# Two transformer blocks on one core: where ScalarE splits the next weights, and what stands around it

## What was changed

It has four parts. None changes what is computed, and TensorE's list of instructions stays as it is.

1. ScalarE's `group_and_slab` goes: the copy of one slab more at a group's end. The same copies are now made by `split_weights` of the next group, behind the stages in between (or by `split_weights` in `prep`).
2. VectorE's `prep(n)` of an HGRN2 head begins with `low_weights` for the slab behind hg's next, which had come with the next group, behind `prep`.
3. VectorE's running sum stands directly behind the logarithm, before `head_a(n-1)`.
4. `ssm_v2(2)` and `ssm_v2(3)` move from behind mx 5 to behind mz 4, after `ssm_sum(0)`.

```diff
@@ SSM_PIECES
-              ("mz", 3): ["c 3"], ("oh", 7): ["a 4"], ("mx", 5): ["b 4", "v2 0", "v2 1", "v2 2", "v2 3"],
-              ("mz", 4): ["c 4", "sum 0"], ("om", (0, 0)): ["v2 4"], ("om", (0, 1)): ["a 5"],
+              ("mz", 3): ["c 3"], ("oh", 7): ["a 4"], ("mx", 5): ["b 4", "v2 0", "v2 1"],
+              ("mz", 4): ["c 4", "sum 0", "v2 2", "v2 3"], ("om", (0, 0)): ["v2 4"], ("om", (0, 1)): ["a 5"],
@@ schedule()
         if h:
             put("hq", h, ("head_a", n - 1))
-        put("hq", h, ("prep_sum", n))
-        if h:
             put("hi", h, ("head_b", n - 1))
@@ ScalarE
-            def group_and_slab(g):
-                group(g)
-                split_until(min(SLABS, FIRST_UNIT[g + 1] // PER + SPL))
...
-            stages = {..., "group": group_and_slab, ...}
+            stages = {..., "group": group, ...}
@@ VectorE, prep(n) of an HGRN2 head
                 i = n - GLA_H
+                low_weights(GROUP_OF[("hg", i)] + 1)
                 dve.wait_ge(exp_ok, n + 1)
@@ VectorE (and its table of stages)
-            def prep_sum(n):
+            def prep_ln(n):
                 dve.wait_ge(sp_ok, n + 1)
                 link(V.tensor_tensor_scan(bc2, seg16, lf2, 0.0, ALU.mult, ALU.add))
```

More of the change, by code:

```diff
@@ L1226, in ssm_sum @@
                 f(r, r, ACT.Exp, scale=-0.5).then_inc(S["r"], 1)
-            stages = {"raw": raw, "raw_meta": raw_meta, "slab": lambda s: split_until(s + 1), "square": square, "norm": norm, "bounds": bounds, "group": group_and_slab, "prep": prep, "prep_ln": prep_ln, "prep_exp": prep_exp, "head_a": head_a, "head_b": head_b, "head_c": head_c,
+            stages = {"raw": raw, "raw_meta": raw_meta, "slab": lambda s: split_until(s + 1), "square": square, "norm": norm, "bounds": bounds, "group": group, "prep": prep, "prep_ln": prep_ln, "prep_exp": prep_exp, "head_a": head_a, "head_b": head_b, "head_c": head_c,
                       "head_d": head_d, "swa_v": swa_v, "swa_a": swa_a, "swa_b": swa_b, "ssm_dt": ssm_dt,
@@ L1742, in ssm_v2 @@
                                        op0=ALU.mult, op1=ALU.subtract).then_inc(tile_lo, 1)
-            stages = {"raw": raw, "raw_meta": raw_meta, "slab": lambda s: low_until(s + 1), "square": square, "norm": norm, "bounds": bounds, "second_start": second_start, "group": group, "prep": prep, "prep_sum": prep_sum, "head_a": head_a, "head_b": head_b,
+            stages = {"raw": raw, "raw_meta": raw_meta, "slab": lambda s: low_until(s + 1), "square": square, "norm": norm, "bounds": bounds, "second_start": second_start, "group": group, "prep": prep, "prep_ln": prep_ln, "head_a": head_a, "head_b": head_b,
                       "head_d": head_d, "swa_a": swa_a, "swa_c": swa_c, "ssm_dt": ssm_dt,
```

## The program it belongs to

```python
# second block, HGRN2: 8 heads of 128, in chunks
f = lb + (1.0 - lb) * sigmoid(f_pre);  k = 1.0 - f;  log_f = log(f);  qa = silu(q)
bcum = cumsum(log_f)                      # inside each chunk
q_dec = qa * exp(bcum);  k_inv = k * exp(-bcum)
scores = tril(q_dec @ k_inv^T);  o_intra = scores @ v
state = exp(blast) * state + k_end^T @ v; o_inter = q_dec @ state
out_a = rmsnorm(o_intra + o_inter) * norm_w * silu(g)

# second block, Mamba-2: 16 heads of 64 in 2 groups
xbc = silu(conv4(xbc));  y = y_diag + y_off + d_skip * x_in;  y = y * silu(z)
y = y * rsqrt(mean(y*y, per group) + eps) * norm_w       # out_b
h = h + concatenate([out_a, out_b]) @ w_out
h = h + (silu(gate) * val) @ w_down                      # gate, val = conv3(rmsnorm(h) @ w_up)
```

## Baseline

| | |
|---|---|
| time, median of 3 runs | 1829.56 us |
| the profiled execution's own time | 1829.56 us |
| its span, first to last instruction | 1827.8 us |
| busy PE / PEld | 1777.7 us (97%) / 1542.5 us (84%) |
| busy DVE / ACT / POOL | 1166.6 (64%) / 724.3 (40%) / 10.4 (1%) |
| mean granted clock of TensorE | 0.991 of full speed |
| DMA, mean over the span | 84 GB/s, 154.23 MB |

### Its profile

One profiled execution on the slowest core, in us unless ns is written; L12 is line 12 of the kernel. 1 busy time (PEld: TensorE's weight loads), 2 busy tenths in 40 slices (PEclk: granted clock), 3 DMA queues, 4 the chain that ended last, 5 costly groups with the idle time before them and its releaser, 6 DMA issues.

```text
span 1827.8 us, 27230 instructions
## 1 busy us (share of the span) xinstructions
PE 1777.7 (97%) x11004; PEld 1542.5 (84%) x11004; DVE 1166.6 (64%) x1798; ACT 724.3 (40%) x1097; POOL 10.4 (1%) x10
## 2 busy tenths in 40 slices
PE   7999999999999999999999999999999999999997
PEld 5777777778878888888998988999989999999885
DVE  5666556656567777633575665678688877777333
ACT  5333433332343333333545445443444533333221
POOL 0000000000000000000000000000000000000000
PEclk9999999999999999999999999999999999999999
DMA  5222222222233333233221122222222222233321
GB/s 194 81 71 79 81 81 82 80 81 93 92 89 96 92 95 101 94 96 100 71 77 63 59 66 63 70 65 64 70 70 69 78 89 91 93 93 93 104 92 58
DMA packets 44332, 154.23 MB, mean 84 GB/s; under 512 B 5792, under 2 KB 6048, under 8 KB 44208
## 3 DMA queue, kind: packets, MB, share of 16 engines
q1 hardware_dynamic: 44208, 152.50, 27.0%
HBM read 150.39 MB, written 2.10 MB: 83 GB/s over the span
## 4 chain that ended last, share of the span: by engine, by line
PE 78%; DVE 10%; ACT 5%; issue 2%; DVEq 2%; ACTq 2%; DMA 0%; POOL 0%; POOLq 0%; SPq 0%
PE ps L600 77%; ACT arena L904 3%; DVE arena L1255 3%; DVEq L1751 2%; ACTq L1235 2%; DVE w_lo L1252 2%; DVE arena L1262 2%; PE ps L604 1%; ACT L909 1%; ACT w_hi L904 1%; DVE arena L1258 1%; DVE arena L1269 1%; DVE arena L1643 0%; DVE u_lo L1446 0%; DMA w_raw<-weights 0%
## 5 line engine op out<-in xcount | busy, mean ns | idle before, releaser
L600 PE MATMUL ps<-u_hi,w_hi 128*128 128x264 f32 (+3 forms) x2376 | 652.5, 328 | 15.0 <-DVE w_lo L1252 9.8
L600 PE MATMUL ps<-u_hi,w_lo 128*128 128x264 f32 (+3 forms) x2376 | 643.9, 324 | 0.0
L600 PE MATMUL ps<-u_lo,w_hi 128*128 128x264 f32 (+3 forms) x2376 | 642.0, 324 | 0.0
L600 PEld LDWEIGHTS ps<-u_hi,w_hi 128*128 128x128 f32 (+1 forms) x2376 | 398.3, 190 | 60.8 <-issue 11.8
L1252 DVE TENSOR_TENSOR w_lo<-w_raw,w_hi 128x1024 fp32r<-128x1024 f32 x280 | 342.5, 1223 | 142.7 <-ACT w_hi L904 129.8
L600 PEld LDWEIGHTS ps<-u_hi,w_lo 128*128 128x128 f32 (+1 forms) x2376 | 397.2, 189 | 37.1 <-issue 2.3
L600 PEld LDWEIGHTS ps<-u_lo,w_hi 128*128 128x128 f32 (+1 forms) x2376 | 396.8, 189 | 36.2 <-issue 1.1
L904 ACT ACTIVATE w_hi<-w_raw 128x1024 fp32r<-128x1024 f32 x280 | 294.6, 1052 | 315.9 <-PE ps L600 310.2
L1262 DVE SCALAR_TENSOR_TENSOR ffn<-full,par,ffn 128x512 f32<-128x512 f32 (+2 forms) x176 | 132.3, 752 | 80.9 <-ACT ffn L904 77.7
L904 ACT ACTIVATE ffn<-full,par 128x512 f32<-128x512 f32 x88 | 67.7, 770 | 277.9 <-DVE full L1255 277.9
L904 ACT ACTIVATE arena<-arena 128x528 f32<-128x528 f32 (+10 forms) x189 | 96.5, 533 | 160.7 <-DVE arena L1262 63.7
(11 more groups left out here) (140 smaller groups left out, 1508.7 us busy)
## 6 DMA issues: line engine op xcount, KB each, us to landing
w_raw<-weights SPq DMA_DIRECT2D x280, 512.0 KB, 3.6
h_res<-xT SPq DMA_DIRECT2D x4, 512.0 KB, 7.0
outT<-h_res SPq DMA_DIRECT2D x8, 256.0 KB, 2.1
cst<-consts SPq DMA_DIRECT2D x1, 730.0 KB, 10.2
seg<-consts SPq DMA_DIRECT2D x1, 256.0 KB, 10.0
par<-params SPq DMA_DIRECT2D x1, 244.0 KB, 2.7
msk<-cmask SPq DMA_DIRECT2D x1, 128.0 KB, 10.6
h_res<-metaT SPq DMA_DIRECT2D x1, 64.0 KB, 10.0
```

Source lines behind the costliest of these rows:

```text
L600: return nc.tensor.matmul(out, lhsT, rhs, start=start, stop=stop)
```

## A guess before measuring

TensorE, 97% busy, was taken as the bound, changed only in its waits and the clock after them. Heads 29, GLA -3.4, Mamba-2 and om 24, clock 12 sum to 61.6 over 1829.56: 1891 us, range 1862 to 1910.

## Timing with the edit

Change in run time: +2.9%.

The changed kernel takes 1878.99 us, the median of 4 runs (1875.32 to 1896.21), the kernel before beside it 1829.68 us. The ratio is 1.029, 95% interval 1.022 to 1.035: slower by 49 us, inside the predicted range and 12 us under the forecast. The profiled execution took 1893.67 us, so this profile shows 15 us that the median doesn't have.

What follows compares the result with a forecast made beforehand.

Steps and rivals of the forecast that it cites:

- first block: GLA heads: a w_hi copy leaves the path, so TensorE's waits before cb go; -3.4 us.
- six heads: HGRN2 heads: TensorE's wait before head_b grows by 4.4 us in each, 26.5 us in all.
- om (0, 0) to the end of om: Norm pieces moved behind the root cost 6.4 us, stalls from mx 6 to mz 7 5.5, last om groups 3.3.
- `prep` is late: HGRN2 heads, VectorE: prep waits for a w_lo whose w_hi stands behind head_c's copies, and starts 5.6 us late.
- The chain of a head: From hg to head_b over ScalarE and VectorE: +4.4, -1.9 and +1.9 us, so head_b waits 5.9 us instead of 1.46.
- Where TensorE waits: HGRN2 heads: TensorE reaches head_b at the same time as before and takes the whole 5.9 us wait there.
- The clock: TensorE after its waits: 1.7 us per stretch at 1.2 GHz; 9 us in the heads, 3 in the Mamba-2 part.
- The Mamba-2 part: Late w_hi copies stall VectorE behind conv1 and gated squares, and om (0, 0) waits 10 us; 24 us in all.
- Only the heads pay: Rival: VectorE's idle time hides the Mamba-2 stalls, or the moved v2 finds its place; 1860 to 1870 us, chance 0.24.
- The cover holds: Rival: TensorE is the bound and its list is untouched, so nothing moves; 1826 to 1833 us, chance 0.03.
- The shorter ScalarE path wins: Rival: prep does not become late and dropped copies close the head_b waits; 1824 us, chance 0.05.
- It costs more: Rival: all 20 Mamba-2 stalls lie on the path, with two slow stretches a head; 1916 us, chance 0.06.

Runs made afterwards that it cites:

- second profile: The changed kernel run once more, unaltered, for another profile and more times; median 1878.4 us, the profiled run 1879.45 us.
- the run with the copy put back: The changed kernel with one extra w_hi copy put back on ScalarE, behind the group hg only; 1874.68 us, ratio 1.025.
- Part 2 alone: The kernel before with only the early w_lo at the start of the HGRN2 prep on VectorE; 1855.17 us, ratio 1.0148.
- the run without part 2: The changed kernel without the early w_lo at the start of the HGRN2 prep; 1844.23 us, ratio 1.0087.
- part 3 alone: The kernel before with only VectorE's running sum moved ahead of the mask and head_a; 1847.02 us, ratio 1.0102.
- third profile: The changed kernel run a third time, unaltered, for more times and a profile; median 1883.33 us, the profiled run 1874.59 us.
- part 1 alone: The kernel before with only ScalarE's extra w_hi copy behind each projection group left out; 1829.75 us, ratio 1.0003.

## Looking back

### Why the prediction came out as it did

The range held and the sign was right. The terms, in us, with the clock counted where it falls. Measured are the first profile and the second (1893.67 and 1879.45 us), from the starts of groups on TensorE:

| | predicted | first | second |
|---|---|---|---|
| first block | -3.4 | -4.9 | -4.7 |
| first HGRN2 head | 2.4, clock 2 | 2.7 | 3.0 |
| six heads | 26.5, clock 7 | 39.8 | 23.2 |
| last head to om (0, 0) | 8.9, clock 3 | 12.5 | 14.2 |
| om (0, 0) to the end of om | 6.4 + 5.5 + 3.3 | 13.1 | 13.2 |

The first block gains more than the three waits, which were 3.7 us. About 1 us of it is there at 59 us, ahead of the first of them, and at the same place the run with the copy put back, whose code is the same up to there, is 1.3 us behind the kernel before. So that part seems to be the start of the execution and not the change.

**`prep` is late.** 6.5 us behind the evacuation, a `w_lo` right ahead of it: as predicted, to 0.1 us. Part 2 alone makes it late (waits of 4.25 us), the run without part 2 takes the late start away (1.40), and the copy put back moves it by 1.65 us and the first wait with it: the cause is shown.

**The chain of a head.** Late `prep` +4.4, two copies out -1.9, the sum ahead of the mask +1.9: wait of 5.9. Measured 5.78, and each piece by itself: +1.84 (part 3 alone), -1.9 (3.30 to 1.40 when part 1 joins it), so +4.4 for part 2 on top of the two (1.40 to 5.78).

**Where TensorE waits.** This step missed. The prediction had TensorE come "to `head_b` at the same time as before". It doesn't: 2.26 of the 5.78 us are spent 13 us earlier, at `head_a`, for the norm root that `head_d` of the head before makes on ScalarE. That root hangs on the same late `prep`. I had listed what VectorE and ScalarE do from hg on, `head_d` among it, but looked for a TensorE wait at one place only. The sum wasn't touched, because `head_b` can't start before its copies wherever TensorE stands until then. Three other things were. The prediction named a wait of `head_b` under 3 us as the sign that it is wrong, and 5 to 6 us as the sign that it is right. The first profile has 3.52, the two others 0.7 to 2.2: by its own sign the prediction fails in the shorter kind of run, and what it had right is the sum of the two waits where no slow stretch falls between them. Then the last head: its `head_a`, behind mb 0, waits 3.23 us and the clock goes down behind it, +6.5 us to the start of mz 0 in the first profile where the prediction had a shift of 2.1. And the two waits give the clock two places to fall, on which the next point turns.

**The clock.** Mis-sized, and by its mechanism. The term was a price of 1.7 us for each stretch at 1.2 GHz. In the heads it is between nothing and the full price, by what comes next: a stretch from `head_a` to `head_b` is taken out of the wait at `head_b`, one behind `head_b` is paid. In the first profile the clock costs 3.2 us a head, 19 us for the six, in the third 0.1. Since the runs with the cheap kind are more than half, the median has nearly no clock cost in the heads, and gains back most of the 5 us that the heads paid before. The forecast of 7 fits neither kind. In the second profile, which is near the median, the six heads cost 23.2 us where 26.5 + 7 was forecast, and that is most of the 12 us between forecast and median. The Trainium skill, page "TensorE: Matmul & The Clock Gate", section "HAM oscillation — how this bites in real kernels", has the slow clock come back in each turn of a loop with a wait in it. The traces of the changed kernel agree: six heads of six have their stretch, in all three profiles; in the kernel before it was three of six. That each is also paid for in time holds here in one profile only.

**The Mamba-2 part.** From the last head's hg to the end of om the prediction had 27.1 us, clock included, and 25.6 and 27.4 were measured. The total is in part luck. Parts 1, 3 and 4 together, in the run without part 2, lose 20.0 us there; part 2, by the late `prep` of the last head, adds the other 5.6 of the first profile, where the sum had a shift of 2.1; and the 3.3 us of the last om groups did not come. Within that, the stall of 1.8 us behind a conv1 is 1.9 in the trace, and the wait inside om (0, 0) is 10.2 us, as said. The stalls on VectorE cost TensorE less than half of their length (42.6 us of them made 16.6 in part 1 alone). As VectorE's work is the same, the rest came out of its other idle time, as the walk along the path had it. The rows that show why the last om groups cost nothing, in the kernel after, ScalarE and VectorE, to be held against the earlier trace rows:

```profile
1485.94 1.06 ACT L902 ACTIVATE w_hi<-w_raw 128x1024 fp32r<-128x1024 f32 x1
...
1489.28 1.23 DVE L1246 TENSOR_TENSOR w_lo<-w_raw,w_hi 128x1024 fp32r<-128x1024 f32 x1
```

The `w_lo` is that of 1426.11, and it finds its `w_hi` 2.3 us old. The copy had moved behind the square before the one that I took: I read the place from the times and not from the order. om (1, 0) to up2 lasts 29.0 us before and 28.9 after.

**The rivals.** "Only the heads pay" (1860 to 1870) falls by the 16.6 us of part 1 behind the heads. "The cover holds" falls by part 2 alone: TensorE 97% busy, its list untouched, and 26 us lost by one line. The Trainium skill, page "Perfetto Trace Analysis", section "Identifying the Most-Contended Engine", goes first to the engine with the highest occupancy, TensorE's by its weight loads; the trace has these at 84% before and 82% after, the highest of all engines. Yet all of the 49 us come from edits of engines at 64 and 40%. "The shorter ScalarE path wins" was right about the path and is what part 1 alone shows in the heads; it could not show in the change, where part 2 took more. "It costs more" (1916) falls as well: the highest of thirteen runs is 1897.2.

### What to carry to other kernels

An operation that feeds a third engine later may stand anywhere ahead of its use, but what it waits for becomes a condition of all that stands behind it in the list: before moving a `w_lo` to the front of a stage, look at what its `w_hi` stands behind on the other engine. Take a copy off the critical path only at the groups where it lies on it: the same line left out everywhere was worth nothing, left out behind three kinds of groups 15 us. And where a loop has two waits on one chain, price a slow clock by the place where it falls, and profile more than one execution if the runs lie in two heaps.

### What the runs showed that was not expected

- A stretch of 6.7 us at 1.2 GHz cost 0.1 us in front of a wait and 3.2 us behind it. The same kernel took 1873.5 to 1879.5 us in eight runs and 1893.7 to 1897.2 in four; the three profiles, one of the long kind and two of the short, tie the difference to that.
- Waits of 2.3 and 0.7 us, with TensorE busy between them, went with 1.2 GHz as surely as waits of 2.3 and 3.5: in the third profile each of the five heads behind the first has a slow stretch of 6.8 us and no wait longer than 2.3.
- A shorter chain may give nothing: the copy put back took 1.65 us of waiting out of each head and left the head as long as it was, 37.7 us against 37.84, since a stretch at 1.2 GHz, now 3.4 us long, stands on the side where it is paid.
